# First modulation chunks on TensorE's column groups, attention by pairs of query tiles, and a halo of 104 tokens

## The edit

The first core program gets its own opening. It loads 320 tokens instead of 384, and positions and validity as one row that TensorE spreads to all partitions. The first five modulation chunks (20 MB in units) are no longer sums on VectorE: a job takes two units of weights, 512 columns, as the moving operand of four products at a time, one in each group of 32 columns of the array, and a second step adds the groups and turns the row into columns. The first four jobs make shift and scale for two k tiles each, and the projections of keys, values and the first queries advance by these pieces. Attention takes pairs of query tiles and all four remaining chunks at once, between the query products. The halo is 104 tokens instead of 128: the FFN of layer 0 works on 234 columns in place of 258, its down projection on 232 in place of 256. GpSimd splits no weight tile from the first FFN on; VectorE does. The fallback for general inputs keeps the former opening, and the bounds that select it are changed with the halo.

```diff
-Q0 = CHUNK
-QW = WIN - Q0
-Q_CHUNKS = QW // CHUNK
+Q_MOST = WIN - CHUNK
+CHUNKS_MOST = Q_MOST // CHUNK
+SHORT = 24
+FIRST_CHUNKS = LOCAL // CHUNK
+FIRST_WIN = LOCAL + CHUNK
+FIRST_OFF = WIN - FIRST_WIN
+FIRST_Q = FIRST_CHUNKS * CHUNK
...
+POOL_UNTIL = T_FFN0
...
+ROW_UNITS = 20
+ROW_COLS = D // 2
+ROW_K = 4
+ROW_JOBS = ROW_UNITS * ROW_K // KT
+ROW_CHUNKS = 5
+PAIR_JOBS = {0: (0, 0), 1: (0, 1), 2: (0, 2), 3: (0, 3), 6: (3, 0), 7: (3, 1), 8: (3, 2), 9: (3, 3)}
+GATE_JOBS = {4: (2, 0), 5: (2, 1)}
+MADE_BY_ROWS = 2 * len(PAIR_JOBS) + len(GATE_JOBS)
+ROW_UNITS_BEFORE = {T_K: (0, 1), T_Q: (2, 3), T_Q + 2: (4, 5), T_Q + 4: (6, 7), T_AO: (8, 9, 10, 11),
+                    T_AO + 2: (12, 13), T_AO + 4: (14, 15), T_AO + 6: (16, 17), T_AO + 8: (18, 19)}
...
+            def rows(self, pe, job, ps):
+                if job > 0:
+                    pe.wait_ge(self.row_copied, job)
+                for r in range(KT // ROW_K):
+                    u = job * (KT // ROW_K) + r
+                    _, landed, value = self.place(u)
+                    pe.wait_ge(landed, value)
+                    for g in range(ROW_K):
+                        ins = pe.matmul(ps[32 * g:32 * g + 32, :], cond_pad[:, r * ROW_K + g], ada_row[u % ADA_RING][:, g],
+                                        start=(r == 0), stop=(r == KT // ROW_K - 1), tile_position=(0, 32 * g))
+                    ins.then_inc(self.row_unit_used, 1)
+            def copy_row(self, act, job, ps):
+                act.wait_ge(self.row_unit_used, (job + 1) * (KT // ROW_K))
+                if job >= 2:
+                    act.wait_ge(self.row_cols, job - 1)
+                act.activation(row_sb[job % 2], ps, ACT.Copy).then_inc(self.row_copied, 1)
+            def row_columns(self, pe, job, ps):
+                pe.wait_ge(self.row_copied, job + 1)
+                if job > 0:
+                    pe.wait_ge(self.mod_ready, self.made_by_job(job - 1))
+                for c in range(ROW_COLS // P):
+                    ins = pe.matmul(ps[:, c:c + 1], row_sb[job % 2][:, c * P:(c + 1) * P], ones[:, 0:1], start=True,
+                                    stop=True)
+                ins.then_inc(self.row_cols, 1)
...
+            def unit_sync(sp):
+                setup.sync(sp)
+                sp.dma_start(rows_i, rows_in).then_inc(s_pos, 16)
+                half = KT * FIRST_WIN // 2
+                xf = x[:].rearrange("p k n -> p (k n)")
+                for i in range(2):
+                    sp.dma_start(xf[:, i * half:(i + 1) * half], x_first[:, i * half:(i + 1) * half])\
+                        .then_inc((s_x, s_x_rest)[i], 16)
+                setup.sync_ident(sp)
...
+                def scores(tp):
+                    pe.wait_ge(s_rot, 2 + tp)
+                    if tp == 0:
+                        pe.wait_ge(s_kq, T_V + 1)
+                    else:
+                        pe.wait_ge(s_sc, tp)
+                    for j in range(FIRST_CHUNKS):
+                        for v in range(2):
+                            rows = slice(HEAD * v, HEAD * v + HEAD)
+                            ins = pe.matmul(unit_scores(tp)[:, v, j], q1[rows, j, 2 * tp:2 * tp + 2],
+                                            k1_raw[rows, CHUNK * j:CHUNK * j + P], start=True, stop=True)
+                    ins.then_inc(s_qk, 1)
...
+                for b in range(KT // 2):
+                    ada.rows(pe, b, ROWS_PS)
+                    if b == 0:
+                        pe.wait_ge(n_attn.log_ready, 1)
+                    ada.row_columns(pe, b, COLS_PS)
+                    new = range(2 * b, 2 * b + 2)
+                    for n in range(T_K, T_Q + 2 * b if b < 3 else T_Q + 2):
+                        piece(n, new if n < T_Q + 2 * (b - 1) or b == 0 or b == 3 else range(0, 2 * b + 2))
+                pe.wait_ge(s_ident, 16)
+                pe.wait_ge(ada.mod_ready, ada.made_by_job(3))
+                pe.wait_ge(s_kq, T_V + 1)
+                for c in range(FIRST_CHUNKS):
+                    ins = pe.transpose(bank(7)[:, c * P:(c + 1) * P], vT1[:, CHUNK * c:CHUNK * c + P], ident[:])
+                ins.then_inc(s_vT, 1)
+                piece(T_Q + 2, new)
+                piece(T_Q + 3, new)
+                piece(T_Q + 4, range(KT))
+                scores(0)
+                piece(T_Q + 5, range(KT))
+                scores(1)
+                piece(T_Q + 6, range(KT))
+                turn(0)
+                output(0)
+                piece(T_Q + 7, range(KT))
+                scores(2)
+                turn(1)
+                output(1)
+                ada.rows(pe, 4, ROWS_PS)
+                scores(3)
+                turn(2)
+                output(2)
+                pe.wait_ge(s_kq, T_Q + 7)
+                ada.row_columns(pe, 4, COLS_LATE)
+                ada.rows(pe, 5, ROWS_PS)
+                turn(3)
+                output(3)
+                ada.row_columns(pe, 5, COLS_LATE)
...
+                def apply(b):
+                    ks = range(2 * b, 2 * b + 2)
+                    for k in ks:
+                        if k >= 3:
+                            dve.wait_ge(n_attn.in_ready, k - 2)
+                        st.add(dve.tensor_scalar(scaled[k % 3][:, 0:win], xr[:, k], n_attn.gain[:, k:k + 1],
+                                                 n_attn.shift[:, k:k + 1], ALU.mult, ALU.add))
+                    st.wait()
+                    for k in ks:
+                        dve.wait_ge(n_attn.hi_ready, k + 1)
+                        dve.tensor_tensor(in_lo[:, k], scaled[k % 3][:, 0:win], in_hi[:, k].bitcast(F32), ALU.subtract)\
+                            .then_inc(n_attn.in_ready, 1)
...
+                def maxima(tp):
+                    i = tp % 3
+                    dve.wait_ge(s_qk, tp + 1)
+                    if tp >= 3:
+                        dve.wait_ge(s_pT, tp - 2)
+                    keys = bias_win[:].unsqueeze(1).to_broadcast([P, 2, FIRST_CHUNKS, P])
+                    dve.tensor_tensor(probs1[:, i].rearrange("p (v j) k -> p v j k", v=2), unit_scores(tp), keys,
+                                      ALU.add).then_inc(s_sc, 1)
...
-                            product(pe, self.ps(n), self.base + n, self.lo, self.w).then_inc(ws.done, 1)
+                            lo, split = (self.lo - q0_unit, (ao_hi, ao_lo)) if first else (self.lo, None)
+                            product(pe, self.ps(n), self.base + n, lo, self.w, split=split).then_inc(ws.done, 1)
+                        if self.jobs:
+                            job = 6 + n // 2
+                            if n % 2 == 0:
+                                ada.rows(pe, job, bank(6))
+                            else:
+                                ada.row_columns(pe, job, bank(5))
...
+            attn_out = OutProjection("attn_out", T_AO, halo - REACH, local + REACH, mod_col(0, 2), n_ffn[0], attn_out_ready)
+            rec_out = OutProjection("rec_out", T_RO, own - REACH, OWNX, mod_col(1, 2), n_ffn[1], rec_out_ready, y)
+            ffns = [Ffn(0, T_FFN0, halo, local, n_ffn[0], n_rec, False),
+                    Ffn(1, T_FFN1, own, BLOCK, n_ffn[1], n_out, True)]
```

More of the change, by code:

```diff
@@ L250, in trunk @@
         in_full = alloc(ctx, "in_full", [P, KT, OWNX])
+        full_flat = in_full[:].rearrange("p k n -> p (k n)")
+        rows_f = full_flat[0:1, 0:2 * FIRST_WIN]
+        row_sb = [full_flat[:, i * ROW_COLS:(i + 1) * ROW_COLS] for i in range(2)]
         front = ExitStack()
@@ L276, in trunk @@
             with ffn:
+                ada_acc = [alloc(ffn, f"ada_acc{i}", [P, D]) for i in range(2)]
                 ua = [alloc(ffn, f"ua{i}", [P, LOCAL]) for i in range(2)]
@@ L384, in pool_all @@
             def pool_all(self, pool):
-                for n in range(POOL_EVERY - 1, N_SPLIT, POOL_EVERY):
+                for n in range(POOL_EVERY - 1, POOL_UNTIL, POOL_EVERY):
                     self.split_lo(pool, n, self.lo_ready_pool)
@@ new lines, in made_by_job, with finish_job @@
+            @staticmethod
+            def made_by_job(job):
+                return sum(2 if j in PAIR_JOBS else 1 for j in range(job + 1))
+            def finish_job(self, dve, job, ps):
+                dve.wait_ge(self.row_cols, job + 1)
+                if job in GATE_JOBS:
+                    chunk, half = GATE_JOBS[job]
+                    at, n = chunk * KT + half * KT // 2, KT // 2
+                    dve.tensor_tensor(mod[:, at:at + n], ps[:, 0:n], vec[:, C_ADA_B + at:C_ADA_B + at + n], ALU.add)\
+                        .then_inc(self.mod_ready, 1)
+                    dve.wait_ge(self.mod_ready, self.made_by_job(job))
+                    return
+                chunk, b = PAIR_JOBS[job]
+                m, bias_cols = (t[:, at:at + 2 * KT].rearrange("p (c t) -> p c t", t=KT)[:, :, 2 * b:2 * b + 2]
+                                for t, at in ((mod, chunk * KT), (vec, C_ADA_B + chunk * KT)))
+                dve.tensor_tensor(m, ps[:, 0:4].rearrange("p (c t) -> p c t", t=2), bias_cols, ALU.add)\
```

(71 more changed lines are left out.)

565 lines of the change are left out of this document (410 added, 155 removed).

## What the kernel has to compute

```python
c_act = silu(c)
for i in range(2):
    sh1, sc1, g1, sh2, sc2, g2 = split(c_act @ ada_w[i] + ada_b[i], 6)   # ada_w[i]: 1024 x 6144
    h = rmsnorm(x, norm1_w[i]) * (1 + sc1) + sh1
    y = attention(h) if i == 0 else hgrn2(h)
    x = x + g1 * y
    h = rmsnorm(x, norm2_w[i]) * (1 + sc2) + sh2
    x = x + g2 * conv_ffn(h)                   # 1024 -> 2 x 2816, taps of 3 tokens, gate, -> 1024
return rmsnorm(x, final_norm_w)
# attention: 16 query heads of 64, 2 key heads; a chunk of 64 queries sees its own
# and the chunk before; softmax with a learned sink; rotary on 16 of the 64
```

## Where the time went without the edit

| what | value |
|---|---|
| time, median of 3 (lowest, highest) | 707.43 us (693.86, 709.17) |
| the profiled execution, its time | 694.52 us |
| its span on the slowest core | 692.5 us |
| PE, DVE, ACT, POOL busy | 85%, 71%, 43%, 10% |
| data moved | 154.00 MB |
| 40 to 60 us: rate of the DMA, granted clock | 337 GB/s, 0.50 |
| 120 to 140 us: DVE busy, granted clock | 18.50 of 20 us, 0.50 |
| 340 to 360 us: PE busy, DVE busy, granted clock | 20.00, 19.13 of 20 us, 1.00 |
| 360 to 380 us: PE busy, DVE busy | 20.00, 19.26 of 20 us |
| 380 to 400 us: PE busy, DVE busy | 20.00, 16.58 of 20 us |

### Profiler output for the unedited kernel

How to read it: one execution, slowest core, us unless ns; L and a number is a source line. 1 busy time by engine, 2 the same in 40 slices (tenths; PEclk the granted TensorE clock), 3 DMA queues, 4 the chain that set the end, 5 groups by cost and what they waited for, 6 DMA issues and landing times.

```text
span 692.5 us, 11210 instructions; the slowest of 8 cores (685.8 to 692.5 us)
## 1 busy us (share of the span) xinstructions
PE 590.1 (85%) x4505; PEld 566.0 (82%) x4505; DVE 488.4 (71%) x773; ACT 295.5 (43%) x559; POOL 70.2 (10%) x34
## 2 busy tenths in 40 slices
PE   0427967869789999899999979988997899999993
PEld 0226966539679999899999969988997899999993
DVE  4478998957589989799999855694895555443332
ACT  2505433552355545444545676971244221212222
POOL 0001110001111312211313201100000000000000
PEclk9957995559969999999999989999998989999997
DMA  8998782416918988688755615439874999998811
GB/s 130 310 341 312 223 268 74 141 62 216 316 52 234 309 275 286 229 265 261 235 183 159 214 55 179 126 122 328 275 280 173 282 324 299 339 354 270 305 57 34
DMA packets 39224, 154.00 MB, mean 222 GB/s; under 512 B 3968, under 2 KB 8448, under 8 KB 33024
## 3 DMA queue, kind: packets, MB, share of 16 engines
q1 hardware_dynamic: 39168, 153.24, 69.0%
HBM read 152.70 MB, written 0.52 MB: 221 GB/s over the span
## 4 chain that ended last, share of the span: by engine, by line
PE 53%; DVE 23%; ACT 7%; DMA 7%; issue 5%; SPq 3%; DVEq 0%; ACTq 0%
PE ps L412 16%; PE ps L403 15%; DVE ada_acc L481 8%; PE ps L1096 6%; PE ps L1101 5%; DVE w_hi_lo L374 4%; DMA w_raw<-in_w 4%; DMA ada_raw<-in_ada 3%; PE ps L495 2%; ACT w_hi_lo L369 2%; SPq L679 2%; PE ps L546 1%; PE ps L421 1%; PE ps L887 1%; DVE AT L1489 1%
## 5 line engine op out<-in xcount | busy, mean ns | idle before, releaser
L403 PE MATMUL ps<-in_hi_lo,w_hi_lo 128*128 128x258 f32 (+3 forms) x1680 | 229.6, 297 | 14.2 <-DVE in_hi_lo L576 7.4
L403 PEld LDWEIGHTS ps<-in_hi_lo,w_hi_lo 128*128 128x128 f32 x1680 | 220.5, 197 | 21.1 <-issue 14.3
L374 DVE TENSOR_TENSOR w_hi_lo<-w_raw,w_hi_lo 128x1024 fp32r<-128x1024 f32 x75 | 98.7, 1326 | 21.2 <-ACT w_hi_lo L369 20.6
L369 ACT ACTIVATE w_hi_lo<-w_raw 128x1024 fp32r<-128x1024 f32 x100 | 103.1, 1050 | 21.5 <-DMA w_raw<-in_w 21.4
L374 POOL TENSOR_TENSOR w_hi_lo<-w_raw,w_hi_lo 128x1024 fp32r<-128x1024 f32 x25 | 68.7, 2748 | 381.1 <-ACT w_hi_lo L369 381.1
L481 DVE SCALAR_TENSOR_TENSOR ada_acc<-ada_raw,cond_silu,ada_acc 128x1024 f32<-128x1024 f32 x63 | 95.3, 1513 | 13.8 <-DMA ada_raw<-in_ada 12.4
L412 PE MATMUL ps<-in_full,w_late 128*128 128x130 f32 x832 | 101.1, 280 | 3.2 <-DVE in_full L572 3.2
L412 PEld LDWEIGHTS ps<-in_full,w_late 128*128 128x128 f32 x832 | 98.5, 195 | 3.5 <-issue 3.3
L1140 ACT ACTIVATE ua<-ps,vec 128x256 f32<-128x256 f32 (+1 forms) x44 | 22.4, 510 | 141.5 <-PE ps L412 63.9
L1101 PE MATMUL ps<-g_hi_lo,w_hi_lo 128*128 128x256 f32 x528 | 67.0, 284 | 3.2 <-DVE g_hi_lo L1172 3.2
L1101 PEld LDWEIGHTS ps<-g_hi_lo,w_hi_lo 128*128 128x128 f32 x528 | 64.8, 192 | 3.9 <-issue 3.9
(11 more groups left out here) (181 smaller groups left out, 668.5 us busy)
## 6 DMA issues: line engine op xcount, KB each, us to landing
w_raw<-in_w SPq DMA_DIRECT2D x108, 512.0 KB, 5.2
w_late<-in_w SPq DMA_DIRECT2D x82, 512.0 KB, 8.5
ada_raw<-in_ada SPq DMA_DIRECT2D x36, 1024.0 KB, 8.5
ada_late_raw<-in_ada SPq DMA_DIRECT2D x12, 1024.0 KB, 7.4
x<-in_x SPq DMA_DIRECT2D x3, 512.0 KB, 15.6
out<-x SPq DMA_DIRECT2D x2, 256.0 KB, 2.3
probs<-in_masks SPq DMA_DIRECT2D x1, 448.0 KB, 12.0
vec<-in_vec SPq DMA_DIRECT2D x1, 257.5 KB, 3.3
```

The costliest lines, as they stand in the source:

```text
L369: act.activation(w_hi[n % W_RING], self.raw(n), ACT.Copy).then_inc(self.hi_ready, 1)
L374: eng.tensor_tensor(w_lo[n % W_RING], self.raw(n), w_hi[n % W_RING].bitcast(F32), ALU.subtract).then_inc(ready, 1)
L403: ins = pe.matmul(ps, a[s][:, k], b[:, k, cut], start=(k == 0 and j == 0), stop=(k == KT - 1 and j == 2))
```

## Forecast, written ahead of the run

Bounds: landing bytes and VectorE's attention work before the FFN, TensorE's triples with VectorE's splits in it. 692 - 59 (front) - 20 (first FFN) - 4 (recurrence) = 609; with spread between executions 617 us, range 592 to 645.

## Measured

The kernel now needs 3.8% less time.

| | before | after |
|---|---|---|
| median, 10 executions each | 705.31 us | 669.2 us |
| lowest | 693.86 | 668.7 |
| ratio, with its 95% interval | | 0.9622 [0.9598, 0.9646] |
| the profiled execution, its time | 694.52 | 668.96 |
| span of the slowest core | 692.5 | 667.1 |

The kernel is 3.8% faster. The forecast was 617 us, in a range of 592 to 645. Executions in which some cores were granted a lower clock, and take some per cent longer for it, are left out of the ratio; the medians contain them.

The account below looks back on a forecast made before the run.

Parts of the forecast that it names:

- this trade: First FFN: 21 splits move from GpSimd (2.7 us each) to VectorE, 91% busy there; 8.1 us a triple, not 7.8.
- The triple: First FFN, two up products and a down product: 5.71 + 2.83 us becomes 7.8 at 234 columns, taken as 8.1.
- the forecast 178: First FFN stage: 178 us at 8.1 us a triple, against some 198 before; 20 us gained.
- The front: Everything before the first FFN tile, which was to start at about 135 us instead of 193.7: 59 us gained.
- The opening: Start of the kernel: what the fourth row job needs, 12.4 MB, has landed at about 45 us.
- The attention: After the opening: six query tiles in some 20 us, four units of about 7 us set by VectorE, ending near 97.
- The output projection: After the attention: eight tiles and four jobs end near 130 us; the norm brings the first FFN tile to about 135.
- bound from the loads alone: Before the FFN: the loads alone, 33 MB, would allow the first FFN tile at 104 us.
- Column groups: Row jobs: products run side by side, about 3 us with transposition; one after the other costs some 30 us, still faster.
- The recurrence: Behind the first FFN: the narrower halo gives about 4 us.
- The rival to slower: float32r products under 256 columns run at plain float32 rate: kernel about 1150 us; slower by over 2% 0.05.

Follow-up runs that it names:

- the base: The changed kernel itself, run again unedited as the base of the follow-up runs: 669.92 us (667.79 to 674.02).

## Review

### Why the direction was right and the size wrong

**The outcome.** The kernel went from 692.5 to 667.1 us of span on the slowest core, 3.8% faster by the measured ratio. The forecast was 617 us, made of a span of 609 and 8 us for the spread between executions, so the span was off by 58 us: 47 ahead of the first FFN, 6 in it and 4 behind it. The main cause of the gain that was had is the first FFN (of layer 0): 14.0 us of 25.4; 11.6 came ahead of it. The FFN's part came from two edits that need each other: the products narrowed from 258 and 256 columns to 234 and 232, and GpSimd no longer splits weight tiles. With the halo back at 126 tokens and all else as changed, the stage took 190.7 us on core 0; with GpSimd splitting again and all else as changed, 191.4; before 196.5; after 181.0. So each undone alone costs about 10 us of the stage. With GpSimd splitting again the whole kernel took 686.7 us instead of 669.9 on the same chip; the whole kernel's price of the halo has no such pair of runs on one chip.

**How GpSimd cost so much.** While GpSimd split a tile (2.75 us), a VectorE multiply-add took about 3.4 us instead of 1.28. In the whole kernel, GpSimd's 21 extra splits took 17.2 us of splits off VectorE, and VectorE's multiply-adds and gate products took 18.8 us longer in all. VectorE was 91% busy in this stage before, so little of that could be hidden once TensorE's own work got shorter: with GpSimd splitting at the narrow width TensorE was idle for 7.6 us of the stage on core 0 instead of 1.1, and its granted clock fell to half (1.2 GHz) for a stretch in the middle of the stage on seven of eight cores, which happens on none without these splits. At the old width TensorE was idle for 3.1 us of 196.5. With GpSimd away VectorE's 17 extra splits in the stage, of 1.2 us each, fit, and TensorE was busy for all but 0.1 us from 240 to 360 us. The forecast had both sides of this trade and valued it as a loss of 0.3 us a triple (two up products and a down product), some 7 us; at the narrow width it is a gain of 10.4 us in the stage (9.4 against the base on the same chip), and of some 4 behind it (from the last down product to the second FFN's first, 165.8 us against 169.9 on core 0). The Trainium skill, SBUF — State Buffer, "SBUF: two separate sides", says that VectorE with two SBUF inputs and GpSimd hold a shared port pair exclusively, each for a whole instruction. The trace agrees as far as it goes: the multiply-add that began beside the split took 3.4 us and ended 1.1 us behind it.

**The triple.** Forecast 7.8 us on TensorE, and 8.1 in all; measured 8.04, and 8.04 in all. That 8.1 came near is luck: two errors cancel, the trade with GpSimd, which cost nothing, and the size of a narrower product, which was taken in proportion to its columns. It is 111.7 ns at 234 columns and the same at 232, against 119 at 258. A plain float32 instruction of one column takes 105 ns (1.68 us for 16), so something besides the columns sets it. The Trainium skill, TensorE: Matmul & The Clock Gate, "LDWEIGHTS", gives a weight load in ns as its columns over 1.2, an estimate of 107 ns for 128 columns. The 105 and 111.7 ns measured here lie within 5 ns of it; that the load is what sets them no run here tests. The stage took 190.4 us instead of the forecast 178: 22 triples of 8.04 are 177 us, and three modulation column steps of 1.7 us (5 us) and the waits of the first tiles for loads and splits (some 8) were not in the sum. They were not in its 198 us for the stage before either, which took 204.4; so the gain, 14.0 us for 20, is off by less than the stage.

**The front, 59 us forecast, 11.6 measured.** This is the step that failed: the sum by which the first FFN tile would start at 135 us, from the time at which bytes land and from VectorE's work in the attention. It failed in three places: 25 us in the opening, 12 in the attention, 10 in the output projection and its norm, which make the 47 us by which the FFN began later than forecast (182.1 against 135).

- The opening. The fourth row job (a row job makes 512 modulation values on TensorE) was put at 45 us, when its bytes have landed. It ran at 59.5, since the jobs follow each other 13 to 16.5 us apart on one chain: job 1.9 to 3.0, copy, transposition 1.1, modulation and split, then 36 or 60 products of keys, values and first queries in 7.2 and 10.2 us, at a granted clock of 0.60 between 20 and 40 us. The next query tile started at 70 us, while the forecast went on from 45. The steps ahead of each piece were never summed; only bytes were.
- The attention. Six query tiles (20 us) and four attention units at 7 us each were to take 52 us, from 45 to 97; they took 64, from 70 to 134. Two of the units took 13.4 us or more, because ScalarE computed the next unit's exponents (3.2 us, behind VectorE's maxima) before it copied the transposed probabilities that TensorE waited for, 6.4 us at a time. With these two operations exchanged the attention ended 10 to 11 us sooner on core 0 and the FFN began 8 to 9 us sooner; in a pair of kernels with the fifth and sixth job moved ahead, the exchange took the time from 668.4 to 663.6 us. VectorE's work per unit was the wrong bound; the round trip through three engines set it.
- The output projection. Forecast 33 us, measured 41 on the slowest core (39 to 45 on the eight), and 6 instead of 5 for the norm. The forecast's bound from the loads alone, 104 us for the start of the FFN, holds only if they never stand. The one queue of loads goes in order, and stood 35.8 us at the unit whose buffer the fifth job frees, a job placed late in the attention; the core moved 1 GB/s from 80 to 100 us. Then the projection waited for weight tiles, 9 and 12 us of its chain. With seven eighths of eight later units' bytes left out, the projection shrank from 42.4 to 35.5 us on core 3 and from 41.6 to 35.7 on the mean of the eight. Moving the fifth and sixth job ahead, and then the splits of the projection's first tiles too, did not help: the queue stood at the next thing that waited (30.4 us at a weight tile, then 32.7 at a later unit), and with both moved the kernel took 668.4 us against 669.9. In that kernel TensorE also spent 11.8 us of the projection at half clock instead of 3.8, on the mean, which by an estimate costs 4 us and may hide what the earlier loads gave. So late bytes cost the projection some 6 us; what the order of the jobs is worth at an equal clock stays open.

**Column groups.** The forecast took half-array products that run side by side as evidence that four column groups do, and that held: 16 instructions of 512 columns took 1.90 us, 119 ns each. At the 0.86 ns per column of the plain float32 rows (112 ns for 130 columns) they would need 7 us one after the other, by an estimate. The 3 us for a job with its second step were 3.6 with the copy between them.

**The recurrence.** The narrower halo was to give 4 us there. On the slowest core nothing was gained behind the first FFN: its products got narrower (189 instructions in 25.3 us instead of 26.7), but it then waited 10.8 us for a weight tile instead of 9.8, and 9.2 us for a modulation unit ahead of the second FFN. On the median core 2.7 us were gained from the last product of the FFN on, and the runs give them to GpSimd's leaving and not to the halo. With GpSimd splitting again the median core took 293.9 us there against 289.3; with the halo of 126 core 0 took 309.5 against 309.0 with the narrow one on the same chip.

**The rival to slower.** The forecast feared that float32r products under 256 columns would run at the rate of plain float32. They don't: 111.7 ns at 234 columns, against an estimate of 403 from the plain rows.

### What to carry to other kernels

Sum a front as a chain of steps, each with its copy and its wait through every engine, before its bytes are divided by a bandwidth; and follow the one queue of loads in its program order, asking of each buffer which instruction frees it and where that stands. To clear one stop of such a queue may only move it to the next in the same stretch, as it did here twice; and look at the granted clock of the stage before such a run is taken to decide. Where VectorE is nearly full, price GpSimd's help by what it does to VectorE's own operations, and try it together with the edit that moves TensorE's limit: here each gave 3 to 6 us and both 13 to 15.5.

### What the runs showed of the hardware that was not expected

- A 128x1024 multiply-add on VectorE with two SBUF inputs took up to 3.43 us beside GpSimd's split and never over 1.29 us in the kernel without such splits (28 of each; means 1795 and 1282 ns).
- A float32r product of 128 by 128 weights costs 111.7 ns at 232 and at 234 columns, 117 at 254 and 120 at 256 (2.81 us for 24, 5.76 for 48): 22 columns fewer saved 5 to 8 ns, where proportion would give 10.
- Four products in four groups of 32 columns of the array run nearly at once: 119 ns per instruction of 512 columns, against an estimate of 440 for one at the 0.86 ns per column of the plain rows.
- An edit of the order also moved TensorE's granted clock: with row jobs ahead, the same projection had 11.8 us at half clock on the mean of eight cores instead of 3.8, and took 43.9 us instead of 41.6 with less idle time in it.
